# Swapping the alignments of weight buffers and transposed tokens in a two-layer encoder

## What was changed

All tiles of a partition follow one another in the order in which they are allocated; `over` puts a tile on an earlier one. The 64 bytes of `shift` move from ahead of the ring to ahead of `hT_hi`. Modulo 512 bytes, `ring`, `ring_lo`, `w_hi` and `dsilu` go from 192 to 128, `hT_hi` and `hT_lo` from 128 to 192, and `dhid_hi` and `dhid_lo` from 192 to 128. `ypT_hi`, `yaT_hi` and `yaT_lo` stay at 192. The experts' `hid` and `hidp`, which lie over `hT_hi`, and `gpre`, `prob` and `cst` behind `hT_lo` move up by 64 bytes; `h` and `gpost` move down by 64. The experts' weight slots stay where they are, and `st` shrinks by 64 bytes.

```diff
         kT = sb("kT", [P, 4, S])
-        sb("shift", [P, SHIFT // 4])
         ring = [sb("ring0", [P, 8 * C4])]
...
-        sb("gap", [P, (addr["early"] + 4 * UNIT * 7 + SHIFT - plan_top[0]) // 4])
+        sb("gap", [P, (addr["early"] + 4 * UNIT * 7 - plan_top[0]) // 4])
         ring += [sb("ring1", [P, 8 * C4])]
...
         hs = sb("hs", [P, NT, D])
+        sb("shift", [P, SHIFT // 4])
         hT_hi = sb("hT_hi", [P, DT, S], F32R)
         hT_lo = sb("hT_lo", [P, DT, S], F32R)
...
-        st = sb("st", [P, 64])
+        st = sb("st", [P, 48])
...
-        ypT_hi = sb("ypT_hi", [P, 4, S], F32R, over="hT_hi", skip=SHIFT)
-        yaT_hi = sb("yaT_hi", [P, 4, S], F32R, over="hT_lo", skip=SHIFT)
-        yaT_lo = sb("yaT_lo", [P, 4, S], F32R, over="hT_hi", skip=4 * 4 * S + SHIFT)
-
-        dhid_hi = sb("dhid_hi", [P, 4, S], F32R, over="qT", skip=SHIFT)
-        dhid_lo = sb("dhid_lo", [P, 4, S], F32R, over="kT", skip=SHIFT)
+        ypT_hi = sb("ypT_hi", [P, 4, S], F32R, over="hT_hi")
+        yaT_hi = sb("yaT_hi", [P, 4, S], F32R, over="hT_lo")
+        yaT_lo = sb("yaT_lo", [P, 4, S], F32R, over="hT_hi", skip=4 * 4 * S)
+
+        dhid_hi = sb("dhid_hi", [P, 4, S], F32R, over="qT")
+        dhid_lo = sb("dhid_lo", [P, 4, S], F32R, over="kT")
         dsilu = sb("dsilu", [P, 2, C4], over="vv")
```

## The computation

```python
# x: (1, 256, 1024) float32; two layers
for layer in range(2):
    hn = rmsnorm(h, mix_norm_pre[layer])
    proj = hn @ w_in[layer]                    # (256, 2048): u, q, k, v
    y_pool = pool_mixer(u, pool_w[layer], pool_scale[layer])
    y_na = neighbourhood_attention(q, k, v, na_rpb[layer])
    mix = concat([y_pool, y_na]) @ w_out[layer]
    h = h + rmsnorm(mix, mix_norm_post[layer])
    hn = rmsnorm(h, ffn_norm_pre[layer])
    if layer == 0:
        f = (silu(hn @ dense_w_gate) * (hn @ dense_w_up)) @ dense_w_down      # 4096 hidden
    else:
        f = top-2 of 8 experts, each a SwiGLU with 3584 hidden
    h = h + rmsnorm(f, ffn_norm_post[layer])
```

## Where the time went without the edit

| what | value |
|---|---|
| median of 3 runs | 1300.39 us (1299.2 to 1303.34) |
| the profiled execution's own time | 1301.04 us |
| span in its trace | 1299.2 us |
| TensorE matmul busy | 1256.6 us (97%) |
| TensorE weight loads busy | 782.8 us (60%) |
| VectorE, ScalarE, GpSimd busy | 402.9, 284.4, 108.8 us |
| moved by DMA | 443.44 MB, mean 341 GB/s |
| chain that ended last | PE 81%, DMA 13% |

### Its profile

One profiled execution on the slowest core, in us unless ns is written; L12 is line 12 of the kernel. 1 busy time (PEld: TensorE's weight loads), 2 busy tenths in 40 slices (PEclk: granted clock), 3 DMA queues, 4 the chain that ended last, 5 costly groups with the idle time before them and its releaser, 6 DMA issues.

```text
span 1299.2 us, 30063 instructions
## 1 busy us (share of the span) xinstructions
PE 1256.6 (97%) x13899; PEld 782.8 (60%) x13899; DVE 402.9 (31%) x559; ACT 284.4 (22%) x430; POOL 108.8 (8%) x238
## 2 busy tenths in 40 slices
PE   9999999999999999999999999999999779999976
PEld 8888999999989883443453354353354244345323
DVE  6876444444576760200310040110030030031011
ACT  5666334444365740001000000001000000100101
POOL 3334300000000305500000000000000000000000
PEclk9999999999999999999999999999999999999999
DMA  9637765565563599999999999999999999999994
GB/s 302 226 113 236 235 237 185 182 238 185 190 235 130 232 376 384 425 426 424 425 425 426 426 424 424 427 425 424 427 423 425 426 425 426 424 426 425 425 425 190
DMA packets 67152, 443.44 MB, mean 341 GB/s; under 512 B 4536, under 2 KB 10816, under 8 KB 42448
## 3 DMA queue, kind: packets, MB, share of 16 engines
q1 hardware_dynamic: 64880, 433.58, 82.4%
q0 software_dynamic: 2000, 7.38, 2.0%
q10 hardware_dynamic: 144, 0.52, 0.1%
HBM read 439.36 MB, written 2.10 MB: 340 GB/s over the span
## 4 chain that ended last, share of the span: by engine, by line
PE 81%; DMA 13%; DVE 2%; SPq 1%; ACT 1%; issue 0%; ACTq 0%; DVEq 0%
PE psum L1101 31%; PE psum L1110 15%; PE psum L743 9%; PE psum L745 9%; PE psum L744 9%; DMA unit<-in_moe_w_up 6%; DMA unit<-in_moe_w_down 4%; DMA gpost<-in_ffn_norm_post 3%; PE psum L1043 1%; PE psum L1056 1%; PE psum L859 1%; DMA ring<-in_w_in 1%; PE psum L850 1%; SPq L391 1%; PE psum L876 1%; PE psum L772 1%
## 5 line engine op out<-in xcount | busy, mean ns | idle before, releaser
L1101 PE MATMUL psum<-unit,xT 128*32 128x448 f32 x5120 | 485.9, 539 | 13.2 <-DMA unit<-in_moe_w_up 13.2
L1101 PEld LDWEIGHTS psum<-unit,xT 128*32 128x32 f32 x5120 | 164.8, 110 | 328.4 <-issue 301.6
L1110 PE MATMUL psum<-unit,hid 128*32 128x256 f32 x4480 | 248.1, 380 | 12.2 <-DMA unit<-in_moe_w_down 10.0
L1110 PEld LDWEIGHTS psum<-unit,hid 128*32 128x32 f32 x4480 | 144.1, 110 | 113.9 <-DMA unit<-in_moe_w_down 14.1
L1793 DVE TENSOR_TENSOR hidp<-hid,psum 128x448 f32<-128x448 f32 x40 | 36.7, 918 | 521.6 <-PE psum L1101 521.6
L743 PE MATMUL psum<-hT_hi,w_hi 128*128 128x256 f32 x656 | 185.1, 282 | 0.0
L745 PE MATMUL psum<-hT_hi,ring_lo 128*128 128x256 f32 x656 | 183.9, 280 | 0.0
L744 PE MATMUL psum<-hT_lo,w_hi 128*128 128x256 f32 x656 | 183.9, 280 | 0.0
L1468 DVE TENSOR_TENSOR ring_lo<-ring,w_hi 128x2048 fp32r<-128x2048 f32 x63 | 146.2, 2328 | 116.1 <-ACT w_hi L1228 115.8
L1228 ACT ACTIVATE w_hi<-ring 128x2048 fp32r<-128x2048 f32 x70 | 133.2, 1909 | 56.2 <-PE psum L745 51.8
L745 PEld LDWEIGHTS psum<-hT_hi,ring_lo 128*128 128x128 f32 x656 | 125.0, 191 | 0.0
(11 more groups left out here) (258 smaller groups left out, 954.3 us busy)
## 6 DMA issues: line engine op xcount, KB each, us to landing
unit<-in_moe_w_gate SPq DMA_DIRECT2D x64, 1792.0 KB, 34.5
unit<-in_moe_w_up SPq DMA_DIRECT2D x64, 1792.0 KB, 35.5
unit<-in_moe_w_down SPq DMA_DIRECT2D x63, 1792.0 KB, 34.5
ring<-in_dense_w_gate SPq DMA_DIRECT2D x8, 2048.0 KB, 9.0
ring<-in_dense_w_up SPq DMA_DIRECT2D x8, 2048.0 KB, 9.2
ring<-in_dense_w_down SPq DMA_DIRECT2D x8, 2048.0 KB, 7.8
ring<-in_w_in SPq DMA_DIRECT2D x6, 2048.0 KB, 8.9
ring<-in_w_out SPq DMA_DIRECT2D x4, 2048.0 KB, 8.1
```

The lines of the kernel that those rows point to most:

```text
L1101: ins = mm(bank(half, s)[quad(j)], xT[:, s, dt, :], w[:, at:at + FJ], start=dt == 0, stop=dt == DT - 1)
L1110: ins = mm(down_out[s][quad(j)], e[:, half, s, t, :], w, start=half == t == 0 and s != 2, stop=half == 1 and t == FT - 1, skip_group_check ...
```

## A guess before measuring

The prediction took TensorE's pace as the bound in the dense layer and the experts' weight stream from 500 us on. The swap itself counted nothing and a likely faster pace 1 us, giving 1299 us, range 1288 to 1308 us.

## Timing with the edit

The edit hardly moved the run time (+0.17%).

The changed kernel takes 1302.95 us (median of 15 runs, 1301.14 to 1305.5), the kernel before 1300.45 us (15 runs, 1298.34 to 1303.34). The ratio is 1.0017 with an interval of 1.0009 to 1.0025: slower by 1.2 to 3.3 us. That is less than the 0.3% within which the prediction counts a time as unchanged, but it is not nothing.

What follows compares the result with a forecast made beforehand.

Steps and rivals of the forecast that it cites:

- The point of 1299 us: Whole kernel: the forecast time, with 1 us taken as the likely small part of a possible 10 us gain.
- the 0.3% that was the likeliest case: Whole kernel: time within 0.3% of before, chance 0.43, against 0.32 for faster and 0.25 for slower.
- its only term: Matmuls ahead of the experts' weight stream: some lose a conflict of 4 to 5 ns each, 1 us won.
- Time lost or won ahead of some 455 us reaches the end nearly one for one: Products before some 455 us: TensorE sets the order there, so changes of pace reach the end nearly one for one.
- Swapping the two addresses costs and brings nothing: Gate and up: v already has the swapped roles at the same 0.118 us a matmul, so no gain or cost.
- the 2,300 matmuls: Ahead of the experts' weight stream: about 2,300 such matmuls whose pace the swap might alter.
- an unexplained conflict: Half of the mixing projection ran at 0.113 us: a 4 to 5 ns conflict depends on addresses or phase.
- Some time may be won, since the pace isn't fixed: 1 us: Matmuls ahead of the stream: some may take the faster 0.113 us pace, a likely gain of 1 us.
- the 10 us that the point was taken from: Ahead of the stream: gain if all some 2,300 matmuls took the faster pace, giving 1290 us.
- Down keeps its distance and its pace: Down products: both operands at 192 before and both at 128 afterwards, the same distance.
- The strongest way to the slower side, the quick matmuls slowing down, 1307 us: Ahead of the stream: quick matmuls conflict too, some 3 ns on 2,300, 7 us; slower by over 0.3% had chance 0.25.

## Looking back

### Why the prediction was wrong

The main cause: after the swap the products of the mixing layers run slower. Without the opening products, the u, q and k projections of the second mixing layer step at 117.8 ns a matmul instead of 114.4 to 114.8 ns, in both traces of the changed kernel against both of the kernel before, and the output projections of the two layers at 232.8 instead of 230.2 ns. From these means an estimate: 240 matmuls of u, q and k in mixing 1 cost 0.7 to 0.8 us, the opening products of that stage 0.2 us, 192 of the output projections 0.5 us. u, q and k in mixing 0 add 0.15 to 0.7 us (they were slow in one of the two traces of the changed kernel), down 0.3 us; v gives back 0.2 to 0.4 us. That is 1.4 to 2.2 us, and mixing 1 ends 1.3 to 1.6 us later. For mixing 1 alone the terms add up to 0.9 to 1.0 us, and the stage is longer by 0.87 to 1.04 us. (Tiles of the attention, `vv`, `prob_b`, `pt23`, `uT` and `win_a`, move down by 64 bytes as well, which the account of the change does not name; the stage adds up without a term for them.) The time was longer by 0.17% (0.09 to 0.25%), 1.2 to 3.3 us.

The point of 1299 us was 1.4 us on the faster side; the measured 1302.95 us lies in the range of 1288 to 1308 us and inside the 0.3% that was the likeliest case, but on the other side of no change. That it lies in the range is no merit of the sum: its only term had the wrong sign. Point by point:

- *Time lost or won ahead of some 455 us reaches the end nearly one for one.* Right. With weights and tokens at one address modulo 512, mixing 1 ended 5.8 us later and the run took 6.3 us longer.
- *Swapping the two addresses costs and brings nothing, since v already has the roles that the change brings (moving operand at 192, stationary at 128) and steps at the same 0.118 us as gate and up.* This step failed. It held for gate and up, which stay at 117.8 ns either way, and that is 1,500 of the 2,300 matmuls. But v was compared with another stage. Beside it, in the same mixing layer, a part of u stepped at 0.113 us with the roles of before; that difference was read as an unexplained conflict, and it goes, at least for the most part, with the roles. After the swap the slower pace is on u, q and k, the faster one on half of v. Moved up together by 64 bytes, hT and weights kept the pace of before (114.4 ns in mixing 1), so the address of hT is not the cause. What is left is the order of the two, tokens below weights, or the weights' own address; that v, with the weights moving, gains where u, q and k lose speaks for the order, but no run has the weights at 128 with the tokens below them.
- *Some time may be won, since the pace isn't fixed: 1 us.* Wrong in sign. The kernel before already had the better order for u, q and k, which are 480 matmuls over 256 columns (without the opening ones), where v has 192. And the 10 us that the point was taken from counted all 2,300 matmuls as slow, though those 480 mostly ran at the faster pace already.
- *Down keeps its distance and its pace.* Nearly: 227.4 instead of 226.7 ns. The output projections, whose distance goes from 0 to 64 bytes, were not priced; they are the second part of the loss. With their tokens put back at the weights' address modulo 512 in the changed kernel they step at 228.6 ns.
- *The strongest way to the slower side, the quick matmuls slowing down, 1307 us.* The right mechanism, mis-sized: it was put on all 2,300 matmuls, and after the swap only quick ones slowed, of which the mixing layers alone have any number. (All of them slowed when the 64 bytes between weights and tokens were taken out: gate and up took 120.0 ns, and the time was 1307.39 us.)

That the clock falls more often isn't the cause: a granted clock under 0.997 was seen in 28 of 55 runs of the kernel before and in 14 of 26 of the changed one, and among the runs at 0.997 or more the changed kernel is 1.35 us slower where both were timed side by side (1301.97 against 1300.62 us). Nor does it explain alone why the first two profiles differed by only 0.3 us: at the last group of matmuls the changed kernel was 1.37 us behind, and then the last norm of the kernel before started 1.1 us late, behind a transfer.

Left open: why gate and up stay at 117.8 ns, with the same operands and, for gate, the same accumulation banks as u, q and k (only the 48 matmuls that open gate step at 113.3 to 113.7 ns in some traces, one of the kernel before and both of the changed one); and why the long run of u, q and k in mixing 0 takes either pace after the change. What sets those stages apart was not varied.

### What to carry to other kernels

The pace of a row of matmuls is read from the starts, stage by stage, and a rival arrangement has to be compared within one stage: the same operands ran at 113 ns in one layer and at 118 ns in the next. Where the pace of TensorE is the bound, the addresses of the moving and the stationary operand were worth 2 to 6% of a product here (113.3, 117.8 or 120.0 ns), and not symmetrically: swapping two addresses is a change, not a relabelling. A difference of 0.2% needs more than one profile on each side: in the first pair a stretch at the lower clock (0.8 us at the first expert product) and a late transfer (1.1 us at the end) each hid a large part of it. And a pace seen in one stretch of one trace is not yet a rule: without a distance the same 45 steps of the output projection took 10.20 us in one kernel and 10.41 us in another.

### What the runs showed of the hardware

- Matmuls over 256 columns, with a weight load for each, mostly stepped at 113.3 ns, 117.8 ns or 120.0 ns, with the same instructions at the same granted clock of 1.00. With moving and stationary operand at one address modulo 512 the means were 119.7 to 120.0 ns. 64 bytes apart, in the mixing layers, u, q and k averaged 114.4 to 114.8 ns with the moving operand below and 115.1 to 117.8 ns with it above, v 114.9 to 115.9 ns with it below and 117.2 to 117.8 ns with it above. Gate and up took 117.8 ns either way.
- Over 512 columns it was otherwise: the output projections averaged 232.8 ns with the moving operand 64 bytes below the stationary one, and 228.6 to 230.4 ns with no distance.
- A group of matmuls over 256 columns mostly kept its pace from its first few to its end: 24 or 120 in a row at 113 or at 118 ns.
- The Trainium skill (SBUF — State Buffer, section "A bandwidth-pool intuition that's wrong (but worth ruling out)") gives weight loads a read port of their own, independent of that of the moving operand. Taken alone, that gives no reason for the relative address to matter. In the runs it matters: the dense stage took 3.65 us more than in the kernel before with the 64 bytes between the two taken out, and the measurement decides. What in the memory or the engine makes the difference, no run here shows.
